# Two expert tables joined into one with 8 KB rows: 32 gathers of 1 MB into eight places, in place of 64 of 512 KB into sixteen

### Which function is being tuned?

```python
def peer(xn, w_query, sub_keys, expert_u, expert_v):
    ...
    def block(xb):
        ...
        sc, ci = lax.top_k(cand, PEER_TOPK)
        e = (jnp.take_along_axis(i1, ci // PEER_TOPK, axis=-1) * N_KEYS
             + jnp.take_along_axis(i2, ci % PEER_TOPK, axis=-1))
        g = jax.nn.softmax(sc, axis=-1)
        u = expert_u[e]
        act = jax.nn.gelu(jnp.einsum('td,thkd->thk', xb, u).astype(jnp.float32))
        return jnp.einsum('thk,thkd->td', (g * act).astype(xb.dtype), expert_v[e])
...
        x = x + peer(rms_norm_2(x, norm2_g[layer]), w_query[layer], sub_keys[layer],
                     expert_u[layer], expert_v[layer])
    return rms_norm_2(x, final_norm_g)
```

### What does the change do?

The host lays the two tables side by side as one of 16,384 rows of 8 KB (the "up" row, then the "down" row). One gather then fetches both rows of a pick for each partition: 128 rows of 8 KB, 1 MB, into a pair of neighbouring places. There are eight such pairs. A pair is filled again only after TensorE has added the pick's "down" half. Batches shrink from four picks to two, and the last two picks are batches of their own, so there are 17 batches in place of 8. VectorE still takes two batches before `choose(1)`, which are now 4 picks in place of 8. The places of the late weights are reordered so that neighbouring ones come free together; the first four gathers need only the first condition on the queries, as the first eight of 512 KB did.

```diff
@@ -54,7 +54,8 @@
 ROWS = (P, REST)
 TILES = tuple(slice(t * P, t * P + n) for t, n in enumerate(ROWS))
 SLOTS = 16
-BATCH = 4
+BATCH = 2
+PAIR_SLOTS = SLOTS // 2
 
 
 
...
@@ -365,7 +366,7 @@
         queried, keyed = sem("queries_done"), sem("subkeys_scored")
         pick_diff, pick_exp = sem("pick_differences"), sem("pick_exps")
         expert_known = sem("experts_known")
-        gathered = [sem(f"slot_gathered{s}") for s in range(SLOTS)]
+        gathered = [sem(f"slot_gathered{s}") for s in range(PAIR_SLOTS)]
         dotted, activated, coef_ready, added = sem("up_dotted"), sem("up_activated"), sem("coefficients_ready"), sem("down_added")
         fg_in = sem("last_gain_in")
         last_summed, fin_out = sem("last_squares_summed"), sem("last_out")
@@ -418,22 +419,18 @@
         CONST2 = 16 * 16
 
 
-        GATHERS = []
-        for b in range(PICKS // BATCH + 1):
-            if b < PICKS // BATCH:
-                GATHERS += [("up", n) for n in range(b * BATCH, (b + 1) * BATCH)]
-            if b:
-                GATHERS += [("down", n) for n in range((b - 1) * BATCH, b * BATCH)]
-
+        BATCHES = [(n, n + BATCH) for n in range(0, PICKS - BATCH, BATCH)] + [(n, n + 1) for n in range(PICKS - BATCH, PICKS)]
 
         LATE = {"q2": 0, "ua": 4, "wout2": 8}
         LATE_UNITS = 16
 
-        PLACE = (11, 12, 13, 14, 6, 7, 8, 9, 10, 15, 0, 1, 2, 3, 4, 5)
-
-        def gather_of(kind, n):
-            g = GATHERS.index((kind, n))
-            return g % SLOTS, 16 * (g // SLOTS + 1)
+        PLACE = (6, 7, 8, 9, 12, 13, 14, 15, 10, 11, 0, 1, 2, 3, 4, 5)
+
+        def landed_rows(eng, n):
+            eng.wait_ge(gathered[n % PAIR_SLOTS], 16 * (n // PAIR_SLOTS + 1))
+
+        def expert_rows(n):
+            return at(8192 + PLACE[2 * (n % PAIR_SLOTS)] * D, 2, D)
 
         block = ctx.enter_context(nc.Block())
 
@@ -1101,12 +1098,12 @@
             pe.matmul(bank[0][:, 0:2 * P], ident[:], x3_part, start=True, stop=False, skip_group_check=True)
 
             for n in range(PICKS):
-                slot, landed_at = gather_of("down", n)
-                pe.wait_ge(gathered[slot], landed_at)
-                if n % BATCH == 0:
-                    pe.wait_ge(coef_ready, n // BATCH + 1)
+                landed_rows(pe, n)
+                for b, (first, _) in enumerate(BATCHES):
+                    if n == first:
+                        pe.wait_ge(coef_ready, b + 1)
                 for j in range(GROUPS):
-                    m = pe.matmul(bank[0][j * OWN:(j + 1) * OWN, 0:2 * P], spread_coef[:, n, :], slots[:, PLACE[slot], j * 2 * P:(j + 1) * 2 * P],
+                    m = pe.matmul(bank[0][j * OWN:(j + 1) * OWN, 0:2 * P], spread_coef[:, n, :], expert_rows(n)[:, 1, j * 2 * P:(j + 1) * 2 * P],
                                   start=False, stop=n == PICKS - 1, skip_group_check=True)
                 m.then_inc(added, 1)
 
@@ -1209,15 +1206,15 @@
                 pool.wait_ge(unit_done, units)
                 pool.dma_start(late[:, PLACE[n], :], late_d[n]).then_inc(late_in[n // 4], 16)
 
-            load_late(0, U["xkb"] + 1)
-            load_late(1, U["xv"] + 2)
-            load_late(2, U["xv1"] + 1)
+            load_late(9, U["xkb"] + 1)
+            load_late(4, U["xv"] + 2)
+            load_late(5, U["xv1"] + 1)
             pool.wait_ge(unit_done, U["xv1"] + 4)
             pool.dma_start(perm, perm_d).then_inc(perm_in, 16)
-            load_late(3, U["pwout"] + 4)
+            load_late(6, U["pwout"] + 4)
             pool.wait_ge(y_ready, KC)
-            load_late(4, U["pwout"] + 14)
-            load_late(5, U["xq"] + 2)
+            load_late(0, U["pwout"] + 14)
+            load_late(1, U["xq"] + 2)
 
             for h in range(XH):
                 pool.wait_ge(xs_rinv, h + 1)
@@ -1234,8 +1231,8 @@
                          (peer_gain, g2_d.to_broadcast([P, D])), (lnv[:, 0, :], lnv_d[0:1, :].to_broadcast([P, DH2])),
                          (lnv[:, 1, :], lnv_d[1:2, :].to_broadcast([P, DH2]))) + tuple(
                              (final_gain[j * OWN:(j + 1) * OWN, :], gf_d[:, j * 2 * P:(j + 1) * 2 * P].to_broadcast([OWN, 2 * P])) for j in range(GROUPS))
-            for n in range(6, 10):
-                load_late(n, U["xo"] + 2 * (n - 6))
+            for k, n in enumerate((2, 3, 8, 7)):
+                load_late(n, U["xo"] + 2 * k)
             pool.wait_ge(norm_sum, 3)
             for n, (dst, src) in enumerate(constants):
                 pool.wait_ge(unit_done, U["ffn"] + 3 * n + 3)
@@ -1251,17 +1248,16 @@
                 pool.dma_start(late[:, PLACE[n], :], late_d[LATE_UNITS + n]).then_inc(late_in[n // 4], 16)
 
 
-            for g, (kind, n) in enumerate(GATHERS):
-                if g == 0 or g == KC:
-
-                    pool.wait_ge(queried, g // KC + 1)
-                if n % 8 == 0 and kind == "up":
+            for n in range(PICKS):
+                if n in (0, PAIR_SLOTS // 2):
+
+                    pool.wait_ge(queried, 2 * n // PAIR_SLOTS + 1)
+                if n % 8 == 0:
                     pool.wait_ge(expert_known, n // 8 + 1)
-                if g >= SLOTS:
-                    before, m = GATHERS[g - SLOTS]
-                    pool.wait_ge(dotted if before == "up" else added, m + 1)
-                pool.indirect_dma_start(slots[:, PLACE[g % SLOTS], :], None, eu_d if kind == "up" else ev_d,
-                                        bass.IndirectOffsetOnAxis(ap=expert[:, n:n + 1], axis=0)).then_inc(gathered[g % SLOTS], 16)
+                if n >= PAIR_SLOTS:
+                    pool.wait_ge(added, n - PAIR_SLOTS + 1)
+                pool.indirect_dma_start(expert_rows(n).rearrange("p a d -> p (a d)"), None, euv_d,
+                                        bass.IndirectOffsetOnAxis(ap=expert[:, n:n + 1], axis=0)).then_inc(gathered[n % PAIR_SLOTS], 16)
         @block.scalar
         def _(act):
             rounded, seq = [0], [0]
@@ -1716,8 +1712,8 @@
                 act.activation(weight[:, hh, :], weight[:, hh, :], ACT.Exp, scale=stat[:, 16:17]).then_inc(pick_exp, 1)
 
             def up_gelu(b):
-                n = slice(b * BATCH, (b + 1) * BATCH)
-                act.wait_ge(dotted, (b + 1) * BATCH)
+                n = slice(*BATCHES[b])
+                act.wait_ge(dotted, BATCHES[b][1])
                 act.activation(gelu[:, n], dots[:, n], ACT.Gelu_apprx_tanh, scale=stat[:, 16:17]).then_inc(activated, 1)
 
             scores_out(0)
@@ -1736,7 +1732,7 @@
             up_gelu(0)
             up_gelu(1)
             pick_weights(1)
-            for b in range(2, PICKS // BATCH):
+            for b in range(2, len(BATCHES)):
                 up_gelu(b)
             sqrt_ahead()
             act.wait_ge(added, PICKS)
@@ -2372,18 +2368,17 @@
                 after(dve.tensor_scalar(weight[:, hh, :], weight[:, hh, :], wsum[:, hh, :], None, ALU.mult))
 
             def up_dots(b):
-                for n in range(b * BATCH, (b + 1) * BATCH):
-                    slot, landed_at = gather_of("up", n)
-                    dve.wait_ge(gathered[slot], landed_at)
-                    dve.tensor_tensor_reduce(slots[:, PLACE[slot], :], slots[:, PLACE[slot], :], x3_gained, 1.0, 0.0, ALU.mult, ALU.add, dots[:, n:n + 1])\
+                for n in range(*BATCHES[b]):
+                    landed_rows(dve, n)
+                    dve.tensor_tensor_reduce(expert_rows(n)[:, 0, :], expert_rows(n)[:, 0, :], x3_gained, 1.0, 0.0, ALU.mult, ALU.add, dots[:, n:n + 1])\
                        .then_inc(dotted, 1)
 
             def coefficients(b):
-                n = slice(b * BATCH, (b + 1) * BATCH)
+                n, count = slice(*BATCHES[b]), BATCHES[b][1] - BATCHES[b][0]
                 dve.wait_ge(activated, b + 1)
                 after(dve.tensor_tensor(coef[:, n], gelu[:, n], weight.rearrange("p a k -> p (a k)")[:, n], ALU.mult))
-                dve.tensor_tensor(spread_coef[:, n, :], fold.unsqueeze(1).to_broadcast([P, BATCH, OWN]),
-                                  coef[:, n].unsqueeze(2).to_broadcast([P, BATCH, OWN]), ALU.mult).then_inc(coef_ready, 1)
+                dve.tensor_tensor(spread_coef[:, n, :], fold.unsqueeze(1).to_broadcast([P, count, OWN]),
+                                  coef[:, n].unsqueeze(2).to_broadcast([P, count, OWN]), ALU.mult).then_inc(coef_ready, 1)
 
             choose(0)
             residual_scale()
@@ -2486,7 +2481,7 @@
...
-        "stream": stream, "late": late, "eu": a["expert_u_2"][0], "ev": a["expert_v_2"][0],
+        "stream": stream, "late": late, "euv": np.concatenate([a["expert_u_2"][0], a["expert_v_2"][0]], axis=1),
```

More of the change, by code:

```diff
@@ L81, with build @@
 (G_MIX, G_X, G_FFN, G_FINAL, G_NORM1, G_NORM2, CONV_B, CONV_LNG, CONV_LNB, G_OUT2, G_BOTH) = range(11)
-def build(nc, stream, late_d, eu_d, ev_d, xT_d, memT_d, cols_d, dw_d, onehot_d, relb_d, pos_d, w1_d, w2_d, ident_d,
+def build(nc, stream, late_d, euv_d, xT_d, memT_d, cols_d, dw_d, onehot_d, relb_d, pos_d, w1_d, w2_d, ident_d,
```

### What did one profiled run look like?

One profiled execution on the slowest core, in us unless ns is written; L12 is line 12 of the kernel. 1 busy time (PEld: TensorE's weight loads), 2 busy tenths in 40 slices (PEclk: granted clock), 3 DMA queues, 4 the chain that ended last, 5 costly groups with the idle time before them and its releaser, 6 DMA issues.

```text
span 731.7 us, 12242 instructions; the slowest of 8 cores (719.6 to 731.7 us)
## 1 busy us (share of the span) xinstructions
PE 628.7 (86%) x4586; PEld 536.4 (73%) x4586; DVE 557.8 (76%) x1305; ACT 365.5 (50%) x748; POOL 122.8 (17%) x165
## 2 busy tenths in 40 slices
PE   7899999999999999999999999999999973323325
PEld 6799999888888747989899999999997642100001
DVE  2789998999999967878738999879857838663341
ACT  2664435588787546547547555546546722110001
POOL 2020030000000000000210000000000224768630
PEclk9999999999999999999999999999999998555555
DMA  8775598455645477865565788987697399999992
GB/s 224 250 180 181 177 246 275 124 155 144 126 121 113 134 198 218 257 201 144 174 202 171 210 262 255 242 234 236 211 289 230 124 304 303 316 312 310 320 341 87
DMA packets 44027, 157.30 MB, mean 215 GB/s; under 512 B 5440, under 2 KB 5920, under 8 KB 43584
## 3 DMA queue, kind: packets, MB, share of 16 engines
q1 hardware_dynamic: 26976, 96.22, 44.5%
q0 software_dynamic: 16992, 60.29, 28.4%
HBM read 155.28 MB, written 0.16 MB: 212 GB/s over the span
## 4 chain that ended last, share of the span: by engine, by line
PE 50%; DMA 18%; DVE 15%; ACT 6%; POOL 6%; issue 3%; another core or an unknown queue 0%; SPq 0%; POOLq 0%; DVEq 0%; ACTq 0%
DMA arena<-in_ev,arena 8%; PE bank L464 7%; PE bank L457 6%; DMA ring_raw<-in_stream 6%; DVE ring_lo L1754 6%; PE bank L458 6%; PE bank L459 6%; POOL arena L1263 6%; PE bank L885 4%; PE bank L466 3%; DVE arena L1830 3%; PE bank L498 2%; DMA arena<-in_late 2%; ACT arena L1418 2%; ACT ring_hi L1274 2%
## 5 line engine op out<-in xcount | busy, mean ns | idle before, releaser
L1754 DVE TENSOR_TENSOR ring_lo<-ring_raw,ring_hi 128x1024 fp32r<-128x1024 f32 x167 | 203.1, 1221 | 56.0 <-ACT ring_hi L1274 55.8
L1274 ACT ACTIVATE ring_hi<-ring_raw 128x1024 fp32r<-128x1024 f32 (+1 forms) x179 | 176.8, 996 | 78.3 <-DMA ring_raw<-in_stream 51.9
L457 PE MATMUL bank<-operand_parts,ring_hi 128*128 128x256 f32 (+1 forms) x536 | 156.3, 292 | 5.0 <-DVE ring_lo L1754 3.8
L458 PE MATMUL bank<-operand_parts,ring_hi 128*128 128x256 f32 (+1 forms) x536 | 151.1, 282 | 0.0
L459 PE MATMUL bank<-operand_parts,ring_lo 128*128 128x256 f32 (+1 forms) x536 | 151.0, 282 | 0.0
L464 PE MATMUL bank<-operand_parts,ring_hi 128*128 128x416 f32 x416 | 126.9, 370 | 0.2 <-DVE ring_lo L1754 0.2
L457 PEld LDWEIGHTS bank<-operand_parts,ring_hi 128*128 128x128 f32 x536 | 102.4, 191 | 14.3 <-DVE ring_lo L1754 7.2
L466 PE MATMUL bank<-operand_parts,ring_lo 128*128 128x208 f32 x416 | 107.1, 257 | 0.0
L458 PEld LDWEIGHTS bank<-operand_parts,ring_hi 128*128 128x128 f32 x536 | 102.6, 191 | 0.5 <-issue 0.2
L459 PEld LDWEIGHTS bank<-operand_parts,ring_lo 128*128 128x128 f32 x536 | 102.5, 191 | 0.0
L1830 DVE SCALAR_TENSOR_TENSOR arena<-arena 128x256 f32<-128x256 f32 x240 | 101.0, 480 | 1.5 <-ACT arena L1366 0.9
(11 more groups left out here) (395 smaller groups left out, 1079.9 us busy)
## 6 DMA issues: line engine op xcount, KB each, us to landing
ring_raw<-in_stream SPq DMA_DIRECT2D x178, 512.0 KB, 4.9
arena<-in_late POOLq DMA_DIRECT2D x32, 512.0 KB, 7.3
arena<-bias_rows POOLq DMA_DIRECT2D x8, 384.0 KB, 6.2
arena<-in_memT SPq DMA_DIRECT2D x4, 256.0 KB, 7.3
arena<-in_xT SPq DMA_DIRECT2D x1, 1024.0 KB, 12.7
arena<-in_xr POOLq DMA_DIRECT2D x1, 1024.0 KB, 15.4
arena<-in_w POOLq DMA_DIRECT2D x2, 512.0 KB, 18.8
arena<-in_memT POOLq DMA_DIRECT2D x1, 1024.0 KB, 6.3
```

What stands on the lines that cost most here:

```text
L457: pe.matmul(out, wh, xh, start=start, stop=False, **kw)
L458: pe.matmul(out, wh, xl, start=False, stop=False, **kw)
L1274: act.activation(w_hi[:, slot, 0:n], raw[:, slot, 0:n], ACT.Copy).then_inc(hi_ready, 1)
L1754: dve.tensor_tensor(w_lo[:, slot, 0:n], raw[:, slot, 0:n], (raw if n == 1 else w_hi)[:, slot, 0:n].bitcast(F32), ALU.subtract)\
```

### How long did it take before?

| what | value |
| --- | --- |
| time, median of 3 runs | 730.63 us (728.43 to 731.07) |
| the profiled execution's own time | 733.75 us |
| its span on the slowest core (core 5) | 731.7 us |
| spans of the 8 cores | 719.6 to 731.7 us |
| issue of the first and of the last gather, core 5 | 608.73 us, 702.65 us |
| last of the 256 matmuls of the "down" sums ends | about 727.3 us |
| gathered bytes of a core | 64 x 512 KB = 33.6 MB |

### What did the forecast say?

The prediction took the gathers' transfers as the bound, with DMA engines 95 to 98% busy. Its terms, -5.3 + 2.5 + 0.5, were put at about -2.5 us, with perhaps another 1 us from less spread: 727 us, range 719 to 737 us.

### Faster or slower?

New time over old: 0.9885, so faster.

The changed kernel takes 722.0 us (median, 721.63 to 722.48) against 730.31 us of the kernel before on the same chip; the ratio is 0.9885, with a 95% interval of 0.9866 to 0.9904. It is 8.3 us faster. Executions in which one die shows a lower granted clock and takes longer are left out of all times and ratios in this document, and of the one profile that has this, that of the changed kernel with 16 small rows added to each gather, the other die (cores 0 to 3) is read.

A forecast was written before the change was run, and what follows sets the result against it.

The forecast's parts named there:

- The rate: In the gathers' transfers: rows twice as long and half as many raise 318 to 335 GB/s, 100 us, 5.3 us less.
- Less spread between the DMA engines at the end: At the end of the gathers, where one DMA engine lands late: less spread may give another 1 us.
- The tail behind the last landing: After the last gather lands: the last pick's dot product, GELU and coefficients now come before TensorE, adding some 2.5 us.
- Half as many issues on GpSimd: Gather issues, 0.96 + 0.27 us each, fall from 64 to 32, off the path; VectorE may be disturbed less; no size.
- A queue that runs dry: While the second head is chosen: 12 MB issued just hold or run dry 1 to 2 us; 0.5 us in the sum.

### Why was the prediction wrong: the right mechanism, with its largest side effect sized far too small?

The prediction was 727 us, 3.6 us below the 730.6 us that it started from, by a sum of four terms (they add up to -3.3 us; three of them, -2.3 us, are rounded to -2.5 us). The time is 722.0 us, 8.3 us below the kernel before (ratio 0.9885, interval 0.9866 to 0.9904). Inside the range, but more than twice the forecast gain.

**Main cause.** Rows of 8 KB in place of 4 KB. With everything of the change kept but the rows, put back to 4 KB by two gathers for each pick, the whole gain was gone: the kernel took 730.2 us against 727.4 us of the kernel before on that chip (ratio 1.0027, interval 1.0005 to 1.0049), and its last gather landed 111.9 us after the first issue, near the 112.2 us before the change and not the 103.8 and 103.2 us after it (two chips). With the number of gathers brought back to 64 by small ones (16 rows of 64 B) and the 8 KB rows kept, the kernel took 722.6 us, against 719.5 us of the changed kernel and 727.1 us of the kernel before on the same chip. So of 7.6 us, 4.5 us stay with the longer rows alone, and up to 3.1 us belong to the halved number of gathers. In the profiles that share is smaller: 1.1 of some 8 us by which the last landing moves, on cores 0 to 3.

**The rate, forecast as 5.3 us (335 GB/s): nearly right.** The cores went from 321 to 337 GB/s at the same DMA share (0.98 to 0.99). A packet of 4 KB took 201 ns on average, so 402 ns for two, and a packet of 8 KB 384 ns; each of the 16 engines serves 256 such pairs, so 256 x 18 ns = 4.6 us. The Trainium skill, in "DMA: Bandwidth & Descriptors", section "Why small descriptors are slow (HBM only)", names a fixed cost of about 3 cycles for each packet, 3.5 ns as an estimate from the 850 MHz in the same page's section "Specifications". The direction agrees with this trace, but the saving here is larger, 9 ns by the medians (2 x 159 - 309 ns) and 18 ns by the means; the measurement decides.

**Less spread between the DMA engines at the end, forecast as 1 us: this is the step that failed.** It was worth 3.7 us on the median core of the two profiles. Before, the slowest of the 16 DMA engines signalled a late gather 4.9 us after the eighth (median of the cores, 9.8 us on core 5, which was the slowest); after the change 1.2 us. It goes with the rows and not with the number or the order of the gathers: 3.4 us with 4 KB rows in the changed schedule, 4.9 us with the changed batches in the kernel before, and 1.3 and 1.7 us with 8 KB rows and 64 gathers. The trace of before had the evidence: on core 5 the last gather landed 23.49 us after its issue, the DMA share was 0.05 from 722 to 726 us, less than one engine of sixteen, and the last picks started 1.25 us apart, each waiting for its landing. The Trainium skill, in "DMA: Bandwidth & Descriptors", section "Latency and other measured facts", says that DMA engines 7 and 15 are usually slower than the others in traces, and gives as a best guess contention at the ports through which the engines fetch the descriptors of DMAs issued from GpSimd. One or two late engines on a core agree with that; which ones they were, the records used here don't say.

**The tail behind the last landing, forecast as 2.5 us: right.** From the last landing to the end of the span it was 5.6 us and is 7.7 us, 2.1 us more. With 4 KB rows the kernel with this tail was 2.9 us slower than the kernel before.

**Half as many issues on GpSimd, put at nothing as off the path: also missed.** This is the price of up to 3.1 us in the kernel's time that is given under the main cause. The prediction said that VectorE may be disturbed less, and gave it no term. VectorE is where it shows: while it chose the second head's experts, one to three cores in each of six profiles of kernels with 64 gathers took 14.3 to 21.1 us, and all 16 cores in the two profiles with 32 gathers took 9.7 us. In the profiles' stage this is part of the terms above and not one more.

**A queue that runs dry, forecast as 0.5 us: did not happen.** While VectorE chose the second head's experts the DMA share stayed at 1.00 (core 0). The 12 MB in flight sufficed because the choice took 9.7 us on every core. The 17.9 us that the prediction read off core 5 were a disturbed choice, not its undisturbed length, and GpSimd's issues bring the disturbance: with 32 small gathers (128 rows of 64 B) added to the changed kernel, VectorE's short operations again waited for up to 3.31 us on core 5, the choice took 18.7 us, and the DMA share fell to 0.80 for 20 us. The Trainium skill, in "SBUF — State Buffer", section "SBUF: two separate sides", says that VectorE (in operations of a two-port mode or with two inputs in SBUF) and GpSimd share a pair of SBUF ports, which one instruction locks while the other engine blocks. Waits of short operations beside GpSimd's issues could be that, but no run here shows which operations held the ports, nor why most cores had no such wait.

**The sum.** -4.6 - 3.7 + 2.1 = -6.2 us; on the median core of the two profiles the span went from 723.6 to 717.0 us, 6.6 us less. The metric is the slowest core, and there lies the rest: the time from first issue to last landing ran from 111.2 to 117.4 us over the cores before, and from 102.3 to 105.6 us after (one profile each). The executions say the same. On the chip where both kernels ran side by side, the median core went from 720.1 to 714.6 us, 5.5 us less, and the slowest core from 725.0 to 717.7 us, 7.3 us less (medians over the executions). In the kernel before, core 4 or core 5 was the slowest in 18 of 19 executions there, and these are the two cores whose last DMA engine trailed most in the profile (9.3 and 9.8 us); after the change no core was the slowest in more than 3 of 8. The disturbed choice doesn't fit as well: core 7 had the longest, 21.1 us, at a DMA share of 0.97 to 1.01, and its last landing came 111.2 us after the first issue, as early as on any core. So the last 2 us are most likely the late engines again, though no run takes the two apart.

**What stays open.** Whether it is the length of a row or that both halves now lie in one table: no kernel fetched rows of 4 KB from the joined table. Whether the 18 ns for each pair of packets are a cost of the DMA engine or of the memory that serves two scattered runs in place of one: packets with next to no bytes did lengthen the stage by about their own time, which shows a cost for work without bytes, but not that all of the 18 ns is of this kind. Why longer rows keep the engines together is not shown either, only that they do and that the order of the work doesn't (the kernel before with the changed batches: 728.3 against 727.4 us, ratio 1.0018, interval 0.9998 to 1.0039, engines 4.9 us apart). And why only one to three cores of a chip have the stretched choice isn't known. The price of the number of gathers in the kernel's time is loose: 3.1 us by the medians, but the intervals of the two ratios (0.9862 to 0.9948, 0.9910 to 0.9959) overlap, and the small gathers that stood in for the missing ones have transfers of their own.

### What carries over to other kernels?

Where two tables are always read by the same index, lay them out as one: when the DMA engines are at 0.99 of their time, longer rows buy rate (5% here, from 4 to 8 KB) and, nearly as much, keep the slowest of the 16 engines from trailing. Before a stage's last transfers are costed by their mean rate, look at its last landings: evenly spaced starts that each wait for a landing, under a DMA share of 1/16 or 2/16, are one or two late engines, and their lag is part of what a change of the transfers can give back. On a kernel timed by its slowest core, take a duration from several cores before using it as a bound, since the slowest may show a disturbed one (17.9 us against 9.8 to 11.3 us on six of the eight cores here).

### What did the runs show of the hardware that was not expected?

- The DMA engines of one core drift apart under 4 KB gathers: on core 0 of the kernel before the sixteenth increment of a gather came 1.1 us after the eighth at the start of the stage, and 6 to 8 us at its end. With 8 KB rows it stayed below 3 us to the end, in both profiles of the changed kernel.
- Beside GpSimd's issues of gathers VectorE's short operations waited for up to 3.31 us, on some cores only: a choice of 9.7 us took 18.7 us on core 5 of the changed kernel with 128 small rows added to each gather.
- A wait for DMAs at the end of GpSimd's program was not free: its closing drain began behind the wait, took 10.5 us, and ended the kernel (core 0, 16 small rows) 3.8 us after the output's landing, against 0.4 us in the changed kernel. Moved to SyncE the same wait cost nothing that the trace shows: the kernel ended 7.7 us after the last landing, as the changed kernel does.
- Eight rows of 64 B for one DMA engine appear as one record of 512 B, 64 ns on average; one row of 64 B takes 11 ns, and the 4 B write that signals a gather 9 ns.
